# Two-layer streaming encoder on one core: tile 0 of the norm centred from the accumulator banks, Pool's centring moved to VectorE, bank claims moved, one idle product added

## What was changed

Tile 0 is centred by VectorE directly from the banks, before the reciprocal; ScalarE's copy of the mean waits for that. Tile 1 is centred by VectorE while the reciprocal root is spread. Pool centres nothing; VectorE centres all eight tiles, each just ahead of its own scaling. The claims of the four banks (waits that have long been met, and a semaphore step after each) stand ahead of the last tile's sums, not behind them. The idle products behind the mean's spread are 6, not 5.

```diff
--- before.py
+++ after.py
@@ -371,8 +371,6 @@
         mean_parted, square_parted = sem("mean_parted"), sem("square_parted")
         mean_taken, mean_spread = sem("mean_taken"), sem("mean_spread")
         zero_hi, x_made = sem("zero_hi"), sem("x_made")
-        pool_centred = sem("pool_centred")
-        POOL_CENTRES = (1, 2)
         rstd_ready, rstd_spread = sem("rstd_ready"), sem("rstd_spread")
         centred = sem("centred")
         spread_ready, scaled = sem("spread_ready"), sem("scaled")
@@ -649,12 +647,6 @@
                                allow_slow_non_contiguous=True).then_inc(logf_stored, 16)
                 pool.dma_start(s_logf[l, 0].rearrange("t h -> h t"), logf[:, TP:TOK],
                                allow_slow_non_contiguous=True).then_inc(logf_stored, 16)
-                def centre_some(i):
-                    pool.wait_ge(mean_copied, n(l, i + 1, 2))
-                    for o in POOL_CENTRES:
-                        nc.gpsimd.tensor_tensor(gates[:, o, :], gates[:, o, :], mean_q,
-                                                ALU.subtract).then_inc(pool_centred, 1)
-
                 for t in range(N_KEYS):
                     keys_away(t)
                 for k in range(len(V_TILES)):
@@ -666,8 +658,6 @@
                 pool.dma_start(p_fox_v[l, 0].rearrange("(t p) h d -> p t (h d)", p=P), kv[:, 0:2, fox]).then_inc(kv_stored, 16)
                 pool.dma_start(s_fox_v[l, 0].rearrange("t h d -> t (h d)"), kv[0:TS, 2, fox]).then_inc(kv_stored, 16)
 
-                centre_some(0)
-
                 passed(tails_turned, n(l, 1, 1))
                 pool.dma_start(p_conv[l, 0].rearrange("r (j p) -> (r j) p", p=P), tails_t[0:2 * FT, :]).then_inc(conv_stored, 16)
                 pool.dma_start(s_conv[l, 0].rearrange("r (j p) -> (r j) p", p=P),
@@ -675,8 +665,6 @@
                 passed(logf_stored, 32 * n(l, 1, 1))
                 passed(conv_stored, 32 * n(l, 1, 1))
                 pool.sem_inc(rows_free, 1)
-                if l < DEPTH - 1:
-                    centre_some(1)
 
 
 
@@ -879,16 +867,16 @@
 
                     by_part(part, sum_q, True)
                     by_part(square, sum_sq, True)
+                    for g in range(4):
+                        claim(l, (f"n{g}", i))
+                        settled()
                     pe.wait_ge(r_ready, n(l, KC * i + KC, 2 * KC))
                     by_part(part, gates[:, KC - 1, :], False).then_inc(mean_parted, 1)
                     pe.wait_ge(squared, n(l, KC * i + KC, 2 * KC))
                     by_part(square, gates[:, 2 * KC - 1, :], False).then_inc(square_parted, 1)
-                    for g in range(4):
-                        claim(l, (f"n{g}", i))
-                        settled()
                     pe.wait_ge(mean_taken, n(l, i + 1, 2))
                     spread_out(part_mean).then_inc(mean_spread, 1)
-                    keep_warm(i, 5)
+                    keep_warm(i, 6)
                 elif kind == "tails":
                     pe.wait_ge(tail_copied, n(l, 2 * FT, 2 * FT))
                     b = claim(l, ("tails", 0))
@@ -1214,6 +1202,7 @@
                     act.wait_ge(var_ready, n(l, i + 1, 2))
                     sc.activation(part_spread, part_spread, ACT.Sqrt, bias=eps_t[:]).then_inc(spread_ready, 1)
                     act.wait_ge(mean_spread, n(l, i + 1, 2))
+                    act.wait_ge(centred, n(l, KC * i + 1, 2 * KC))
                     sc.copy(quarters(mean_q), by_quarter).then_inc(mean_copied, 1)
                     g0, b0 = (P_LN1G, P_LN1B) if i == 0 else (P_LN2G, P_LN2B)
 
@@ -1547,28 +1536,22 @@
                     dve.wait_ge(square_parted, n(l, i + 1, 2))
                     ve.tensor_tensor(part_spread, square, part_sq, ALU.subtract).then_inc(var_ready, 1)
 
-                    by_vector = [o for o in range(KC) if o not in POOL_CENTRES]
-
-                    def centre(o):
-                        ve.tensor_tensor(gates[:, o, :], gates[:, o, :], mean_q, ALU.subtract).then_inc(centred, 1)
-
-                    def wait_centred(o):
-                        if o in POOL_CENTRES:
-                            dve.wait_ge(pool_centred, n(l, len(POOL_CENTRES) * i + POOL_CENTRES.index(o) + 1,
-                                                        2 * len(POOL_CENTRES)))
-                        else:
-                            dve.wait_ge(centred, n(l, len(by_vector) * i + by_vector.index(o) + 1, 2 * len(by_vector)))
-
+                    def centre(o, mean):
+                        ve.tensor_tensor(quarters(gates[:, o, :]), quarters(gates[:, o, :]), mean,
+                                         ALU.subtract).then_inc(centred, 1)
+
+                    dve.wait_ge(mean_spread, n(l, i + 1, 2))
+                    centre(0, by_quarter)
                     dve.wait_ge(spread_ready, n(l, i + 1, 2))
                     ve.reciprocal(part_rstd, part_spread).then_inc(rstd_ready, 1)
 
                     dve.wait_ge(mean_copied, n(l, i + 1, 2))
-                    centre(0)
+                    centre(1, quarters(mean_q))
                     dve.wait_ge(rstd_spread, n(l, i + 1, 2))
                     g0, b0 = (P_LN1G, P_LN1B) if i == 0 else (P_LN2G, P_LN2B)
 
                     def scale(o):
-                        wait_centred(o)
+                        dve.wait_ge(centred, n(l, KC * i + o + 1, 2 * KC))
                         ve.tensor_tensor(quarters(gates[:, KC + o, :]), quarters(gates[:, o, :]), by_quarter,
                                          ALU.mult).then_inc(scaled, 1)
 
@@ -1585,14 +1568,11 @@
                                          ALU.mult, ALU.add).then_inc(zero_hi, 1)
                         scale(1)
                         lo(0)
-                        scale(2)
-                        centre(3)
                         for o in range(1, KC):
+                            if o + 1 < KC:
+                                centre(o + 1, quarters(mean_q))
+                                scale(o + 1)
                             lo(o)
-                            if o + 2 < KC:
-                                scale(o + 2)
-                            if o + 3 < KC:
-                                centre(o + 3)
 
                     if i == 0:
                         split_tiles()
@@ -1631,7 +1611,7 @@
 
                     k = Y_PROMPT[n_done]
                     t = Y_PARTS[k][0]
-                    dve.wait_ge(centred, (2 * DEPTH - 1) * (KC - len(POOL_CENTRES)) + n_done + 1)
+                    dve.wait_ge(centred, n(l, KC + n_done + 1, 2 * KC))
                     ve.scalar_tensor_tensor(y_place(k), y_place(k), rstd_c[:, t:t + 1], b_row[:, y_half(k)], ALU.mult,
                                             ALU.add).then_inc(y_done, 1)
```

## The program it belongs to

```python
def layer_norm(x, g, b):
    xf = x.astype(jnp.float32)
    mu = xf.mean(-1, keepdims=True)
    var = jnp.square(xf - mu).mean(-1, keepdims=True)
    return ((xf - mu) * lax.rsqrt(var + LN_EPS) * g + b).astype(x.dtype)
...
    for l in range(DEPTH):                       # DEPTH = 2
        ...
        y = merge_out(oa, ob, ga, gb, w_pa[l], w_pb[l], w_o[l])
        xp = layer_norm(ALPHA * xp + y, ln1_g[l], ln1_b[l])
        f, cst = conv_ffn(xp, ..., w_gate[l], w_up[l], conv_w[l], conv_b[l], w_down[l])
        xp = layer_norm(ALPHA * xp + f, ln2_g[l], ln2_b[l])
        ...                                      # the sample tokens likewise
```

## The kernel as it stood

| what | before |
|---|---|
| median of 3 runs | 916.02 us (915.38 to 916.15) |
| the profiled execution | 915.64 us, its span 913.9 us |
| PE, DVE, ACT, POOL busy | 98%, 66%, 54%, 17% |
| granted TensorE clock over the span | 0.998 |
| spreads of mean and reciprocal root on TensorE, first norm of layer 0 | start 215.71 and 217.16, 0.46 us each |
| tile 0's scaling, and the group's first product, same norm | start 218.06 and 219.17 |
| copy of the spread mean on ScalarE, root, same norm | start 216.24 (0.42 us), 215.97 (0.36 us) |

### One profiled run, no edit

How to read it: one execution, slowest core, us unless ns; L and a number is a source line. 1 busy time by engine, 2 the same in 40 slices (tenths; PEclk the granted TensorE clock), 3 DMA queues, 4 the chain that set the end, 5 groups by cost and what they waited for, 6 DMA issues and landing times.

```text
span 913.9 us, 16843 instructions
## 1 busy us (share of the span) xinstructions
PE 897.1 (98%) x6429; PEld 872.2 (95%) x6429; DVE 600.9 (66%) x1279; ACT 497.8 (54%) x935; POOL 155.5 (17%) x253
## 2 busy tenths in 40 slices
PE   8999999999999999999999999999999999999996
PEld 7989999998999999999999999999989999999996
DVE  5876654888866666546578765648887666564554
ACT  5956554446755555433398565544476555554331
POOL 1325693000000000000010385900000000001000
PEclk9999999999999999999999999999999999999999
DMA  8665597542655445455444565864426544446521
GB/s 247 207 191 158 172 99 212 163 161 70 185 153 148 140 157 150 141 151 149 153 133 148 140 195 160 109 212 145 156 69 194 153 139 157 147 147 211 158 85 57
DMA packets 48560, 139.90 MB, mean 153 GB/s; under 512 B 7908, under 2 KB 14016, under 8 KB 48480
## 3 DMA queue, kind: packets, MB, share of 16 engines
q1 hardware_dynamic: 39088, 124.43, 45.7%
q0 software_dynamic: 8144, 13.41, 6.7%
q10 hardware_dynamic: 1248, 0.98, 0.4%
HBM read 132.67 MB, written 6.24 MB: 152 GB/s over the span
## 4 chain that ended last, share of the span: by engine, by line
PE 93%; DVE 2%; issue 0%; ACT 0%; DVEq 0%; ACTq 0%
PE bank L735 28%; PE bank L737 28%; PE bank L736 28%; PE spares L1032 2%; PE spares L821 2%; PE bank L777 1%; PE bank L778 1%; PE bank L781 1%; PE spares L1004 1%; PE spares L1001 1%; PE spares L990 1%; DVE raw L1635 0%; DVE gates L1553 0%; DVE raw L1627 0%; DVE roped_b L1563 0%
## 5 line engine op out<-in xcount | busy, mean ns | idle before, releaser
L735 PE MATMUL bank<-act_hi,w_hi 128*128 128x320 f32 x1280 | 399.2, 312 | 0.8 <-DVE w_lo L1318 0.8
L737 PE MATMUL bank<-act_hi,w_lo 128*128 128x320 f32 x1280 | 395.5, 309 | 0.0
L736 PE MATMUL bank<-act_lo,w_hi 128*128 128x320 f32 x1280 | 395.4, 309 | 0.0
L1318 DVE TENSOR_TENSOR w_lo<-raw,w_hi 128x1024 fp32r<-128x1024 f32 (+1 forms) x233 | 282.5, 1214 | 102.7 <-ACT w_hi L1077 102.1
L1077 ACT CAST w_hi<-raw 128x1024 fp32r<-128x1024 f32 (+1 forms) x233 | 240.3, 1033 | 152.6 <-PE bank L737 147.3
L735 PEld LDWEIGHTS bank<-act_hi,w_hi 128*128 128x128 f32 x1280 | 240.3, 188 | 8.0 <-issue 4.3
L736 PEld LDWEIGHTS bank<-act_lo,w_hi 128*128 128x128 f32 x1280 | 240.4, 188 | 0.0
L737 PEld LDWEIGHTS bank<-act_hi,w_lo 128*128 128x128 f32 x1280 | 240.3, 188 | 0.0
L735 PE MATMUL bank<-h_hi,w_hi 128*128 128x320 f32 x352 | 108.9, 309 | 0.0
L737 PE MATMUL bank<-h_hi,w_lo 128*128 128x320 f32 x352 | 108.8, 309 | 0.0
L736 PE MATMUL bank<-h_lo,w_hi 128*128 128x320 f32 x352 | 108.8, 309 | 0.0
(11 more groups left out here) (219 smaller groups left out, 1133.6 us busy)
## 6 DMA issues: line engine op xcount, KB each, us to landing
raw<-in_units SPq DMA_DIRECT2D x201, 512.0 KB, 4.0
raw<-in_units SPq DMA_DIRECT2D x32, 448.0 KB, 3.3
bias<-f_rows POOLq DMA_DIRECT2D x16, 192.0 KB, 3.1
kv<-v_rows POOLq DMA_DIRECT2D x10, 128.0 KB, 2.7
raw<-in_units SPq DMA_DIRECT2D x6, 192.0 KB, 7.3
out<-kv POOLq DMA_DIRECT2D x2, 512.0 KB
out<-raw SPq DMA_DIRECT2D x4, 256.0 KB, 2.2
xT<-in_x_t SPq DMA_DIRECT2D x6, 160.0 KB, 7.1
```

The source lines that it names most:

```text
L735: pe.matmul(out, wh, hi[:, k0 + c, :], start=begin and c == 0, stop=False)
L736: pe.matmul(out, wh, lo[:, k0 + c, :], start=False, stop=False)
L737: mm = pe.matmul(out, wl, hi[:, k0 + c, :], start=False, stop=end and c == n_chunks - 1)
L1318: ve.tensor_tensor(w_lo[:, slot, :, :].rearrange("p c e -> p (c e)")[:, 0:w], raw[:, slot, 0:w], hi.bitcast(F32), ALU.subtract).then_inc(l ...
```

## A guess before measuring

TensorE, 98% busy, was taken to bound the kernel; 0.75 us gained over three norms, less 0.3 to 0.75 lost in the groups, left about 0.4 us of gain: 915.6 us, range 914.5 to 916.8.

## Timing with the edit

About level: a run takes 0.19% more time than it did.

The changed kernel is slower: 917.06 us, the median of 13 runs (915.77 to 919.93), beside 915.84 us for 13 runs of the kernel before (914.86 to 917.89). The two medians lie 1.22 us apart; the ratio of the runs is 1.0019, with a 95% interval of 1.0012 to 1.0027, which is 1.7 us, and 1.1 to 2.5 us by the interval. The profiled execution took 916.95 us, its span 915.0 us; the clock granted to TensorE over the span was 0.999 (0.998 before).

The account below looks back on a forecast made before the run.

Parts of the forecast that it names:

- The head: TensorE's wait for tile 0 in each of three norms: tile 0's scaling starts about 0.25 us earlier, 0.75 us in all.
- The 0.1 us that the prediction set against the gain: Before the scaling: tile 0 is centred ahead of the reciprocal, which starts near 216.5, not 216.36; about 0.1 us given back.
- The sixth idle product: Idle product added behind the mean's spread: it ends before the reciprocal is there and costs nothing.
- VectorE's round: VectorE's work per tile in the group: from 1.20 to about 1.33 to 1.40 us, against TensorE's 1.32 us a chunk.
- the small end: TensorE's loss by a group's end, 0.1 to 0.25 us, 0.3 to 0.75 in all, taken at its lower value.
- The step that failed: End of the group: the last low part is due just when ready; TensorE loses 0.1 to 0.25 us by then.
- The way to the other side: Longer VectorE round delays TensorE 0.1 us in each of seven chunks, 0.7 us a norm: 917.4 us; no own chance.
- the 0.05: Whole kernel: the chance given to its being slower by over 0.2%.

## Review

### Why the prediction was wrong

The prediction gave 915.6 us, 0.4 us less than before; the kernel became about 1.7 us slower (ratio 1.0019, interval 1.0012 to 1.0027; median 917.06 us). The head is the stretch of each of the three norms in which TensorE waits for tile 0; the group is the nine products for each of eight tiles behind it. The main cause of the loss is the order of VectorE's work in the group: each tile is scaled right behind its own centring, where the scaling has to wait for the centring's result, and only one tile ahead of the low parts. By this the next unit's low weights, which VectorE makes last, begin 1.23 us later, and TensorE stands still for them. With the same centrings on VectorE, but each ahead of its scaling by a round (and one more of them in the head), the group takes 10.63 us instead of 11.54 and the kernel 915.22 us (ratio to before 0.9994, interval 0.9985 to 1.0003). With the new order alone put into the kernel before, the group grows from 10.62 to 11.53 us and the kernel takes 919.16 us (1.0039, interval 1.0027 to 1.0052).

- **The head: right, and a little better than said.** The prediction had tile 0's scaling 0.25 us earlier in each of three norms, 0.75 us in all. The traces show the heads shorter by 0.37, 0.14 and 0.38, 0.89 in all. Two parts are seen. The centring of tile 0 leaves the stretch between reciprocal and scaling, which falls from 1.70 to 1.32 us. And the bank claims no longer stand between the last sums and the mean's spread: from VectorE's copy of the mean to the spread's first product it was 0.63 us (215.08 to 215.71) and is 0.30 (214.36 to 214.66). That 0.3 us pays for the centring ahead of the reciprocal, so that the reciprocal starts 1.29 us behind the copy, as before (1.28). The 0.1 us that the prediction set against the gain wasn't lost in norms 1 and 3.
- **The sixth idle product: right.** It was to end before the reciprocal is there, and to cost nothing. The spread of the reciprocal root starts only when the reciprocal is there (0.25 us of waiting for it at 216.44); nothing in the head got longer.
- **Pool's part.** Beside Pool's two centrings VectorE's centring of tile 0 took 1.02 us; without them its centring of tile 1, with the same kind of inputs, took 0.49 in the same place. The Trainium skill, GPSIMD Engine Reference, section Specifications, says that Pool shares its memory interfaces with VectorE and contends with VectorE's instructions that have two inputs from that memory; the traces agree, 1.02 against 0.49 us.
- **VectorE's round: right in size.** The prediction had VectorE's work for a tile grow from 1.20 us to between 1.33 and 1.40. The trace shows rounds of 1.33 and 1.42 us (scalings at 219.17 and 226.11, five rounds apart, 1.39 each). TensorE needs 1.32 us a chunk, and inside the group it lost 0.23 us (from its first product to the start of its last three 10.41 us, 10.18 before); the prediction said 0.1 to 0.25. From this it took the small end alone: 0.75 us of gain less 0.3 to 0.75 leaves 0 to 0.45 us, and it went on with 0.4.
- **The step that failed: the sum ended with the group.** The prediction counted the last low part of the tiles, "due just when it is ready", as the last thing that VectorE owes TensorE. It isn't: behind it VectorE makes the low weights of the next unit, 1.22 us of work. TensorE waits for them ahead of the whole unit. Before, these began 10.15 us behind tile 0's scaling (218.06 to 228.21) and were done at 229.43, 0.36 us ahead of the unit's start at 229.79. After, they began 11.38 us behind it (216.97 to 228.35). That is 1.23 us later against a reserve of 0.36, so about 0.9 us lost, which is the growth of the group from 10.62 to 11.54 us. In three norms that is 2.74 us, where the prediction had 0.3 to 0.75. TensorE's wait for these weights is 0.42 us in the list, and between the starts around it 1.13 us lie instead of 0.44. The unit's first product reads only high parts; putting the wait behind it was not tried.
- **What remains without that wait.** With the low weights made ahead of the last low part the group takes 11.05 to 11.07 us and the kernel 916.54 us (ratio 1.0011, interval 1.0002 to 1.0020). So the weights behind the rounds account for about half of the 0.92 us; the rest, 0.43 us, is the group's own waiting for low parts, the last of which this order delays a little more.
- **The way to the other side** that the prediction named, 917.4 us by a loss of 0.1 us in each of seven chunks, came close to the measured 917.06, and with the right engine, but in part by luck: only 0.23 us of a group's loss lies ahead of its last three products, and 0.69 from there to the next unit's start. The prediction's range ended at 916.8 us, below this rival's 917.4, and the rival got no chance of its own: the 0.05 was for slower by over 0.2%, and 917.4 is slower by 0.15%.

VectorE had been idle for 34% of the span, and one operation more or fewer in the group did not decide: with the new order put into the kernel before, where the group has one centring fewer on VectorE, it lost as much. In the changed kernel operations of 0.48 to 0.49 us that don't depend on each other start 0.40 us apart, and a scaling that waits for the centring just before it starts 0.52 us behind it. The Trainium skill, VectorE: DVE Perf Modes, section The DRAIN you can't avoid, says that the next operation doesn't start before the pipeline is empty, though one that is not held starts earlier, and it found no extra cost of a semaphore behind each of eight copies. The traces agree with the earlier start, but here a wait for the operation just before costs 0.12 us, and they decide. In the rounds the new order costs 0.12 us per tile at the centring, and up to 0.1 more where the low part then waits for ScalarE. Of the 1.23 us, 0.52 arise up to tile 2's scaling, where its centring, formerly Pool's, now stands, and 0.71 in the five rounds behind it. With the new order put into the kernel before it is 0.01 and 1.23: there Pool still does that centring, and VectorE waits for ScalarE instead.

### What to carry to other kernels

When work moves to an engine that is off the critical path, follow that engine to the last thing it makes for the bounding engine, beyond the stage that the change touches, and compare how much later that comes with the reserve it had. In a queue of short operations put something else between an operation and the one that needs its result: the same operations in an interleaved order, one of them moved ahead of the group, gave back 0.9 us per group.

### What the runs showed of the hardware that was not expected

- On VectorE the overlap of neighbouring operations was lost where one waited for the other: the 0.40 us between the starts of two operations on 128x320 elements became 0.52, 30% more.
- Four bank claims whose waits had long been met, each with a semaphore step, cost TensorE's queue about 0.3 us; which of the two costs it, no run shows. Put ahead of the last tile's sums they are free where that tile comes late (norms 1 and 3: 0.65 us between the sums, as before), but in the second norm, where the tile was there already, the sums start 0.63 us behind those of the other tiles instead of 0.40, and that norm's head gained 0.14 us instead of 0.37. The timeline, second norm, of the kernel before and of the kernel after:

```profile
452.43 0.48 PE L876 MATMUL bank<-probs,cf 128*32 128x80 f32 x16 [0.18 <-DVE probs L1398]
...
452.83 0.35 PE L876 MATMUL bank<-gates,cf 128*32 128x80 f32 x8
```

```profile
452.18 0.48 PE L864 MATMUL bank<-probs,cf 128*32 128x80 f32 x16 [0.18 <-DVE probs L1387]
...
452.81 0.62 PE L864 MATMUL bank<-gates,cf 128*32 128x80 f32 x16 [0.15 <-issue]
```
